# A decoder layer on eight cores: nine changes of order, loads and early products

### Which function is being tuned?

```
h = rms_norm(x, ln1)
rq, rk, rv, rg, aq, ak, av, gr, ga = split(h @ w_in)
ret = group_norm(retention(rotary(rq), rotary(rk), rv)) * silu(rg)
att = dilated windows (128,1), (512,4), (2048,16), three groups of heads,
      joined by their softmax maxima and denominators
x = x + (sigmoid(gr) * (ret @ w_rb) + sigmoid(ga) * (att @ w_ab)) @ w_o
x = x + square(relu(rms_norm(x, ln2) @ w_up)) @ w_down
x = x + sigmoid(x @ w_pg) * (p @ w_pl)          # p: an embedding of 256 per token
y = rms_norm(x, lnf)
```

### What was edited?

The nine parts, in the order of the time at which they act:

- The first tile of x is loaded ahead of the constants, ln1's gain from ScalarE's queue, and the second half of the first value weights only once that tile is there.
- A head's maxima and sums of the middle group lie side by side, so that four loads bring what eight did.
- The product with the values follows one step later, at the head of the next step.
- Three retention projections of chunk 0 (two of values, one of the gate) are done among the last values.
- In the chunk of the sample tokens the state updates stand one projection later.
- The turn of chunk 15's retention follows two blocks later among the branches.
- The last two turns of the MLP's input stand ahead of the fifth block of up products, in place of the third and fourth.
- ScalarE evicts those two turns in the same place, no longer before the first block.
- The embedding comes turned from the host in one load; its transposes and evictions are gone.

```diff
     cv = [din("cv%d" % g, [4, WINS[g], 512]) for g in range(3)]
-    pp = din("pp", [S, 256])
-    psm = din("psm", [4, 256])
+    pp = din("pp", [128, 2 * NT])
     ln1g = din("ln1g", [1, D])
...
     LAG = 7
-    NIT = NU + LAG + 17
+    NIT = NU + LAG + 18
...
     FIRST += [("smV", 0), ("smV", 1)]
+
+    def st_max(g, t):
+        return 32 + 8 * (t // 4) + t % 4 if g == 1 else 32 * g + t
+
+    def st_sum(g, t):
+        return st_max(g, t) + (4 if g == 1 else 16)
...
     SEQ = [0, 1, 2, 3, 4, 5, 16] + list(range(6, 16))
-    EARLY = {80: (0, 0), 82: (0, 1), 85: (1, 0), 87: (1, 1)}
+    EARLY = {80: (0, 0), 82: (0, 1), 85: (1, 0), 87: (1, 1), 95: (0, 2), 100: (0, 3), 104: (0, 4)}
     NCH = 17
...
     wpl = view("wpl", OP + 8256, 2048, BF16).rearrange("p (k n) -> p k n", k=2)
-    pin = views("pp", OP + 12352, 256, BF16, 4)
-    pp_in = sigs("pp_in", 4)
+    pp_in = board.line("pp_in")
     c_wpl = board.line("c_wpl")
...
         return wm[(2 * j + 1) % 6].rearrange("p (k n) -> p k n", k=4)
-
-    PLE_AT = {}
-    for j in range(1, 7):
-        PLE_AT[j] = range(3 * (j - 1), min(3 * j, 17))
...
         for s in range(NIT):
+            h, x_ = value_step(s - 1)
+            if h is not None:
+                pe_values(h, x_)
             h, x_ = value_step(s)
...
                 pe_project(qk_item(s + LEAD))
-            if h is not None:
-                pe_values(h, x_)
             for it in EXTRA[s]:
...
                 pe_ret_turn(n, 0)
-            if n is not None:
+            if n is not None and i >= 0:
                 pe_ret_gemm(n, 2)
...
                 for g in range(3):
                     ins = T.transpose(out=ps[:, b, 16 * g:16 * g + 16], in_=smx[0:16, 128 * g:128 * (g + 1)], identity=identf[0:16, 0:16])
                 ins.then_inc(*pe_mix("smp_u"))
+            if c is not None and c != 16:
+                pe_ret_scores(c, i)
+            if n is not None and i >= 0:
+                pe_ret_gemm(n, 3)
             if c == 16:
                 pe_new_update(0, i)
                 pe_new_update(1, i)
             elif c is not None:
-                pe_ret_scores(c, i)
-            if n is not None:
-                pe_ret_gemm(n, 3)
+                pe_ret_update(c, i)
+            if n is not None and i >= 0:
+                pe_ret_gemm(n, 4)
             if c == 16:
                 pe_new_update(2, i)
                 pe_new_update(3, i)
-            elif c is not None:
-                pe_ret_update(c, i)
-            if n is not None:
-                pe_ret_gemm(n, 4)
             if c is not None and c != 16:
                 pe_ret_out(c, i)
             if n is not None:
...
                     gemm(ps[:, b, 0:w], pairs).then_inc(*pe_gemm(*key))
-                if f == 0 and bi == 1:
+                if f == 0 and bi == 3:
                     pe_ret_back(15, NCH - 1)
...
                     nu += 1
-                    if j == 0 and fi == 0 and bi in (2, 3):
-                        turn_h(13 + bi)
+                    if j == 0 and fi == 0 and bi == 4:
+                        turn_h(15)
+                        turn_h(16)
                     claim(b, ("um", j, fi, bi))
...
                         nd += 1
-            for t in PLE_AT.get(j, ()):
-                rows = rows_of(t)
-                b = 4 + nd % 4
-                nd += 1
-                claim(b, ("pT2", t))
-                pe.wait_ge(*at("pp", t))
-                for c in range(2):
-                    ins = T.transpose(out=bankbf(b)[:, 128 * c:128 * c + rows], in_=pin[t % 4][0:rows, 128 * c:128 * (c + 1)],
-                                      identity=identb[0:rows, 0:rows])
-                bank_of["ple", t] = b
-                ins.then_inc(*pe_dn("ple", t))
...
                     bank_of["pl", u, hf] = b
-                    pe.wait_ge(*at("pT2", u))
+                    pe.wait_ge(*at("pp"))
                     gemm(ps[0:rows, b, :], [(pT2[:, k, tok], wpl[:, k, 512 * hf:512 * (hf + 1)])
...
         g, _ = tiles(u)
-        st = stat[h % 2][:, 32 * g:32 * g + 32]
+        st = stat[h % 2]
         act.wait_ge(*at("max", u))
...
             ins = A.activation(out=probs(u)[:, c:c + nk], in_=sc[u % 3][:, c:c + nk], func=AF.Exp,
-                               bias=st[:, t:t + 1], accum_out=st[:, 16 + t:17 + t])
+                               bias=st[:, st_max(g, t):st_max(g, t) + 1], accum_out=st[:, st_sum(g, t):st_sum(g, t) + 1])
         ins.then_inc(*act_exp("exp", u))
...
+        A.dma_start(out=grow, in_=ln1g[0:1, 0:512]).then_inc(*c_gt("gr", by=16))
+        A.dma_start(out=grow2, in_=ln1g[0:1, 512:1024]).then_inc(*c_gt("gr", by=16))
         for i in range(2):
...
                     act_turn_k2(TURN_AFTER[it])
+            if s in EARLY and EARLY[s][1] >= 2:
+                c, j = EARLY[s]
+                (act_ret_v if j < 4 else act_ret_gate)(c, c, j)
             if s % 20 == 1 and 20 < s < 100:
...
                 act_ret_apply(p, i - 1)
-            if n is not None:
+            if n is not None and i >= 0:
                 act_ret_v(n, i + 1, 2)
...
                                  func=AF.Sigmoid).then_inc(*act_up(("s1", "s2")[j], f, bi))
-                if f == 0 and bi == 1:
+                if f == 0 and bi == 3:
                     act_ret_back(15)
...
                 turned_h(t - 2)
-        turned_h(15)
-        turned_h(16)
         nu = 0
...
                 for bi, (t0, w) in enumerate(NBLK):
+                    if j == 0 and fi == 0 and bi == 4:
+                        turned_h(15)
+                        turned_h(16)
                     act.wait_ge(*at("up", j, fi, bi))
...
                     nu += 1
-            for t in PLE_AT.get(j, ()):
-                rows = rows_of(t)
-                act.wait_ge(*at("ple", t))
-                A.copy(out=pT2[:, :, 128 * t:128 * t + rows],
-                       in_=bankbf(bank_of["ple", t])[:, 0:256].rearrange("p (c n) -> p c n", c=2)[:, :, 0:rows]).then_inc(*act_ev("pT2", t))
             if j:
...
         g, _ = tiles(u)
-        st = stat[h % 2][:, 32 * g:32 * g + 16]
+        st = stat[h % 2]
         dve.wait_ge(*at("bias", g, h))
...
         for t, k, nk, c in runs(u):
-            ins = V.tensor_reduce(out=st[:, t:t + k], in_=sc[u % 3][:, c:c + k * nk].rearrange("p (i k) -> p i k", i=k),
+            ins = V.tensor_reduce(out=st[:, st_max(g, t):st_max(g, t) + k], in_=sc[u % 3][:, c:c + k * nk].rearrange("p (i k) -> p i k", i=k),
                                   axis=AX.X, op=ALU.max, negate=True)
...
+    def bya(ap, s_):
+        return ap[:, 16 * s_:16 * s_ + 16].rearrange("p (r i) -> p i r", r=4)
+
     def dve_merge1(h):
...
         dve.wait_ge(*at("lsi", h))
-        V.tensor_tensor(out=nat(Nm), in0=nat(ml[:, 0:16]), in1=byr(ml[:, 32:48]), op=ALU.min).then_inc(*dve_cmb("n1", h))
+        V.tensor_tensor(out=nat(Nm), in0=nat(ml[:, 0:16]), in1=bya(ml[:, 32:64], 0), op=ALU.min).then_inc(*dve_cmb("n1", h))
         dve.wait_ge(*at("n1", h))
...
         V.tensor_tensor(out=dd[:, 0:16], in0=Nm, in1=ml[:, 0:16], op=ALU.subtract)
-        V.tensor_tensor(out=nat(dd[:, 16:32]), in0=nat(Nm), in1=byr(ml[:, 32:48]), op=ALU.subtract)
+        V.tensor_tensor(out=nat(dd[:, 16:32]), in0=nat(Nm), in1=bya(ml[:, 32:64], 0), op=ALU.subtract)
         V.tensor_tensor(out=dd[:, 32:48], in0=Nm, in1=nm2, op=ALU.subtract).then_inc(*dve_cmb("dd", h))
...
         V.tensor_tensor(out=dd[:, 0:16], in0=ee[:, 0:16], in1=ml[:, 16:32], op=ALU.mult)
-        V.tensor_tensor(out=nat(dd[:, 16:32]), in0=nat(ee[:, 16:32]), in1=byr(ml[:, 48:64]), op=ALU.mult)
+        V.tensor_tensor(out=nat(dd[:, 16:32]), in0=nat(ee[:, 16:32]), in1=bya(ml[:, 32:64], 1), op=ALU.mult)
         V.tensor_tensor(out=dd[:, 32:48], in0=ee[:, 32:48], in1=stat[h % 2][:, 80:96], op=ALU.mult).then_inc(*dve_cmb("dw", h))
...
                 dve_staged(it)
+            h, x_ = value_step(s - 1)
             if h is not None and x_ >= 4 and x_ % 4 == 0:
...
                 V.tensor_copy(out=wst[:, 0:32], in_=ps[:, bank_of["wp", h], 0:32]).then_inc(*dve_cmb("w", h))
-            if s in EARLY:
+            if s in EARLY and EARLY[s][1] < 2:
                 c, j = EARLY[s]
...
         for f in range(2):
+            if f:
+                pool.wait_ge(*at("x", 0))
             G.dma_start(out=wv0[:, :, f, :], in_=w_v[0, :, 2048 * f:2048 * (f + 1)].rearrange("p (k n) -> p k n", k=8)).then_inc(
...
                     pool_scale(20 * h + x_ + 16)
-            if s in EARLY:
+            if s in EARLY and EARLY[s][1] < 2:
                 c, j = EARLY[s]
...
                 G.dma_start(out=wpl, in_=w_pl[:, :].rearrange("p (k n) -> p k n", k=2)).then_inc(*c_wpl("wpl", by=16))
-            for t in PLE_AT.get(j, ()):
-                rows = rows_of(t)
-                if t >= 4:
-                    pool.wait_ge(*at("ple", t - 4))
-                G.dma_start(out=pin[t % 4][0:rows, :], in_=pp[128 * t:128 * (t + 1), :] if t < 16 else psm[:, :]).then_inc(
```

(17 more changed lines are left out.)

### What does the profiler show before the change?

One profiled execution on the slowest core, in us unless ns is written; L12 is line 12 of the kernel. 1 busy time (PEld: TensorE's weight loads), 2 busy tenths in 40 slices (PEclk: granted clock), 3 DMA queues, 4 the chain that ended last, 5 costly groups with the idle time before them and its releaser, 6 DMA issues.

```text
span 1599.6 us, 26533 instructions; the slowest of 8 cores (1577.9 to 1599.6 us)
## 1 busy us (share of the span) xinstructions
PE 1458.6 (91%) x8921; PEld 777.9 (49%) x8921; DVE 830.8 (52%) x1549; ACT 601.0 (38%) x1322; POOL 273.4 (17%) x332
## 2 busy tenths in 40 slices
PE   5999988989569987998999989999999999999997
PEld 3445545555345543444555544554444444444443
DVE  2134437777543554554443436545646646646776
ACT  5555445555104544666222215431121120120564
POOL 2110004233351433444000001100000000000111
PEclk9999998999758998998999999999999999999999
DMA  9452242331462214112712034544998887972112
GB/s 222 113 109 84 90 86 48 66 67 38 94 116 76 74 49 102 34 35 52 154 40 41 1 75 136 106 73 69 155 168 157 171 139 146 203 140 84 53 80 80
DMA packets 62379, 152.91 MB, mean 96 GB/s; under 512 B 14432, under 2 KB 38121, under 8 KB 57256
## 3 DMA queue, kind: packets, MB, share of 16 engines
q0 software_dynamic: 10544, 43.52, 17.9%
q1 hardware_dynamic: 50168, 63.71, 14.0%
q10 hardware_dynamic: 1536, 43.99, 12.8%
HBM read 173.70 MB, written 65.01 MB: 149 GB/s over the span
## 4 chain that ended last, share of the span: by engine, by line
PE 75%; DVE 6%; issue 5%; DMA 4%; ACT 4%; ACTq 2%; SPq 2%; POOL 1%; DVEq 0%; POOLq 0%
PE psum L289 67%; ACTq L266 2%; PE psum L689 1%; DVE sc L1368 1%; SPq L1916 1%; DVE smq L1438 1%; DMA xr<-x 1%; DMA xt<-x 1%; DVE stat L1377 1%; ACT x2T L1285 1%; ACT pr L1123 1%; DMA lscr<-stT 1%; PE psum L658 1%; PE psum L816 1%; DMA ml<-lscr 1%
## 5 line engine op out<-in xcount | busy, mean ns | idle before, releaser
L289 PE MATMUL psum<-h2T,wm 128*128 128x411 bf16 (+1 forms) x1280 | 230.5, 342 | 14.4 <-DVE rT L1625 14.0
L289 PE MATMUL psum<-wm,rT 128*128 128x512 bf16 (+1 forms) x1088 | 240.8, 380 | 0.1
L1616 DVE TENSOR_TENSOR xb<-psum,xb 128x512 f32<-128x512 f32 (+1 forms) x272 | 186.0, 690 | 44.5 <-DVE xb L1616 29.7
L289 PE MATMUL psum<-wr,hT 128*128 128x512 bf16 x768 | 191.4, 398 | 0.5 <-DVE rt L1682 0.5
L289 PEld LDWEIGHTS psum<-h2T,wm 128*128 128x128 bf16 x1280 | 125.0, 98 | 117.1 <-issue 22.8
L1625 DVE TENSOR_TENSOR rT<-psum,rl 128x411 bf16<-128x411 f32 (+1 forms) x160 | 91.8, 585 | 156.5 <-ACT rl L1259 156.5
L289 PEld LDWEIGHTS psum<-wm,rT 128*128 128x128 bf16 (+1 forms) x1088 | 104.5, 97 | 127.2 <-issue 4.9
L289 PE MATMUL psum<-hT,wqk 128*128 128x512 bf16 x640 | 155.1, 388 | 3.0 <-ACT q0T L1091 2.6
L1259 ACT ACTIVATE rl<-psum 128x411 f32<-128x411 f32 (+1 forms) x160 | 79.9, 514 | 160.6 <-PE psum L289 147.9
L289 PE MATMUL psum<-hT,t1w 128*128 128x411 bf16 (+1 forms) x640 | 120.5, 342 | 0.0
L289 PEld LDWEIGHTS psum<-wr,hT 128*128 128x128 bf16 x768 | 73.8, 102 | 82.5 <-issue 14.0
(11 more groups left out here) (216 smaller groups left out, 2019.7 us busy)
## 6 DMA issues: line engine op xcount, KB each, us to landing
ks<-ck ACTq DMA_DIRECT2D x16, 1023.5 KB, 34.6
vs<-cv ACTq DMA_DIRECT2D x16, 1023.5 KB, 29.8
wm<-w_up POOLq DMA_DIRECT2D x8, 1024.0 KB, 38.2
wm<-w_dn POOLq DMA_DIRECT2D x8, 1024.0 KB, 34.2
y<-xb SPq DMA_DIRECT2D x16, 512.0 KB, 2.7
kt<-rk SPq DMA_DIRECT2D x17, 432.0 KB, 3.4
xr<-x SPq DMA_DIRECT2D x14, 512.0 KB, 3.7
wr<-w_ret POOLq DMA_DIRECT2D x6, 1024.0 KB, 16.7
```

Source lines behind the costliest of these rows:

```text
L289: ins = T.matmul(out, lhsT=l, rhs=r, start=(i == 0), stop=(i == n - 1))
L1616: V.tensor_tensor(out=xv, in0=ps[0:rows, bank_of["dn", j, t, hf], :], in1=xv, op=ALU.add).then_inc(*dve_dn("dadd", j, t, hf))
```

### How fast was the old version?

| | |
|---|---|
| time, median of 3 (lowest to highest) | 1603.13 us (1601.12 to 1603.74) |
| the profiled execution: time, span of the slowest core | 1600.66 us, 1599.6 us |
| TensorE busy | 1458.6 us, 91% |
| VectorE, ScalarE, GpSimd busy | 830.8, 601.0, 273.4 us |
| TensorE busy from 200 to 300, 300 to 400, 400 to 500 us | 86.01, 92.06, 64.83 us |
| TensorE busy from 640 to 680, 1000 to 1100, 1100 to 1200 us | 39.74, 99.87, 95.01 us |
| DMA engines' busy share from 1100 to 1200 us | 0.95 |

### What happened to the run time?

Change in run time: -1.8%.

The changed kernel takes 1574.15 us (median; 1573.29 us the fastest) against 1602.12 us: a ratio of 0.9823, 95% interval 0.9804 to 0.9843, or 28 us less. Executions in which one die ran at a visibly lower clock than the other are left out of all ratios here. The profiled execution took 1574.35 us, its slowest core (core 1) 1573.3 us.

The account below looks back on a forecast made before the run. TensorE was taken to bound the kernel, busy 1458.6 of 1599.6 us; gains of 17 + 5 + 4 + 1 + 3 + 2 + 2 = 34 us, a few expected back as other waits, gave 1571 us, range 1557 to 1586.

Parts of the forecast that it names:

- The MLP: MLP rounds: cache copies issued before the down products end, removing six TensorE waits, 14 us; 34 transposes fewer, some 3 us.
- The prediction's way to a slower kernel: MLP: earlier cache copies hold up the weights, six turns losing 9 us each instead of winning 2; about 1625 us, chance 0.03.
- The values a step later: Attention: of TensorE's 24.2 us waiting for turned probabilities, more than half stays in the tail; 5 us of the rest won.
- The early projections: Attention tail: three early projections fill three gaps but uncover the softmax of the sample tokens; 1 us won.
- Four loads in place of eight: Attention: four loads fewer at 0.44 us, 1.8 us per head, on the path at the tail and partly before; 4 us.
- The start: Kernel start: first tokens share their transfer with 2 MB of weights, half now later; of TensorE's 15.7 us wait, 3 us won.
- Chunk 16, the sample tokens: Sample tokens: the gemm moved ahead of TensorE's 4.6 us wait for the masked keys gives 2 us.
- The turn of chunk 15: Branches: turning chunk 15's retention later removes its short wait (12.0 less 10.0 us), 2 us.
- The late turns of the MLP's input: MLP input: turning its last tiles later was expected to give nothing.

### Why was the prediction right, and where it was not?

The prediction was 1571 us, 1557 to 1586, and the kernel took 1574.15 us, 28 us less than before. What decides is the MLP: with the embedding turned on the host as the only change, the kernel takes 1583.98 us, a ratio of 0.9878, or 20 of the 28 us.

**The MLP, taken at 14 us of waits of TensorE for the relus and what VectorE makes of them, and 3 us of transposes: right in mechanism, a little small.** ScalarE's eviction of the turned embedding had kept its seven cache copies back until the down products were done, so that they were issued when the next up products wanted their relus. Held back in the same way in the kernel after, the copies cost 13 us (1586.97 us). The transposes were 2.9 us: with the copies issued first and the transposes left, an undisturbed core took 438.1 us for the MLP, with the embedding turned on the host 435.2. The term was short by some 5 us on the slowest core: behind some of the waits the granted clock fell to 1.2 GHz for a while (behind one of 2.67 us to a mean of 0.83 over 10 us), and the matmuls that follow pay for that as well. After, all cores have 436.0 us for this stretch and the clock stays at 2.4 GHz.

**What the prediction didn't see: the 17 small loads.** Issuing the copies first, with transposes and loads left, would by the waits have given nearly as much; it took 1594.77 us. In a second profiled execution of that kernel TensorE stood 16.8 us for one 64 KB tile of the embedding, which landed 73 us after its issue. The prediction's way to a slower kernel was that the earlier copies hold up loads. A load did come late there, a tile of the embedding and not the weights, though no run shows that it was the copies which held it up. (The 1625 us given for that case are the forecast plus six losses of 9 us; with the six gains of 2 us that would then be missing as well, it comes to some 1637.) The change escapes it, since it has one load, far ahead of its use.

**The values a step later, taken at 5 us in the heads, while scores are still made, and nothing in the tail behind the last scores: the place was wrong.** Turn, copy and values do stay in series in the tail, but a projection put there fills the gap only if it comes between a turn and its values, as it does with the later values. TensorE's wait for the turned probabilities fell from 18.0 to 14.0 us in the tail and from about 6 to 5 in the heads. With the values back in their own step the kernel took 1579.70 to 1585.91 us, 7 to 9 us more than the change in whole, and the tail of the slowest core 76.3 us in place of 70.6.

**The early projections, taken at 1 us in all, since they uncover the softmax of the sample tokens: the cost was larger than thought.** It is a new wait of TensorE of 4.3 us; before, a projection had covered that softmax. ScalarE's timeline after shows what the wait is made of:

```profile
485.11 1.28 ACT L1309 ACT_TABLE_LOAD   x1 [5.47 <-PE psum L288]
486.41 0.60 ACT L1309 ACTIVATE gs<-psum 128x512 f32<-128x512 f32 x1
487.02 1.28 ACT L1182 ACT_TABLE_LOAD   x1
488.32 0.57 ACT L1182 ACTIVATE smq<-psum,sm 16x384 f32<-16x384 f32 x1
```

The third early projection is a gate. Its Silu wants another table than the Exp of the softmax behind it, and two loads of 1.28 us came into the path. The Trainium skill (ScalarE: Activation LUTs, "What ACT_TABLE_LOAD costs") gives some 1283 ns for the load, which this agrees with, and some 1380 ns more of drain for every switch; of that these lines show nothing, since the next activation begins 0.02 us after either load. From the last values to the first branch product the kernel gained 0.6 us in the median of its cores, and three other kernels with the same order there (start put back, values put back, copies held back) 2.5 to 2.8, although three projections of 1.9 us had left that stretch.

**Four loads in place of eight for a head's maxima and sums, taken at 4 us: not tested alone.** The stretch from the first scores to the last attention projection is 283.0 us in place of 286.4 (medians of the cores), and 283.3 with the values put back; that leaves about 3 us for the loads, which no run isolates. The profiled executions bear it out: 279.6 to 283.3 us in the four with four loads, 286.4 to 290.9 in the four with eight.

**The start, taken at 3 us: nothing, perhaps a loss.** The prediction had the first tokens share their transfer with 2 MB of weights; it is two loads of 512 KB, and the second goes out at 5.23 us in place of about 2.3. The first two tiles come 3 us earlier, the third and fifth later. A likely reason, not shown, is that the weights of the second value projection now go out at 15.20 in place of 18.72 us, among the tiles. The first scores begin at 114.8 us in place of 111.8 (medians of the cores). With the old start put back the ratio was 0.9819 against 0.9823, so the time shows no difference.

**Chunk 16, the sample tokens, taken at 2 us: about 1.** The projection moved ahead of the masked keys (kmsk) shortened TensorE's wait for them from 4.6 to 2.8 us. On the slowest core the next wait, for the retention's gated output (ro), grew from 10.0 to 11.0; its chain runs through the store of the sample states. Over all cores the stretch from the transposes ahead of the first wait to the end of the second took 40.6 us in the median, and 41.5 before.

**The turn of chunk 15, taken at 2 us: nothing.** The wait of 2 us that I gave to it was that of chunk 14, ahead of the branches, which the change doesn't move; it is 2.34 us after:

```profile
743.20 1.01 PE L805 MATMUL psum<-identb,ro 128*128 128x128 bf16 x8 [2.34 <-POOL ro L1863]
```

**The late turns of the MLP's input, taken at nothing: a small loss.** On every core TensorE now waits 1.1 us for their eviction, and the MLP takes 436.0 us in place of the 435.2 with the embedding alone. The slowest core after:

```profile
PE psum L288 <- ACT h2T L1233: 1.1, 1, 1.1
```

So the sum of 34 us had one large term that was some 5 us too small, 6 us in the start and the two chunks that were not there, and an attention term that came by another way. That the forecast came within 4 us of the result is partly luck: these errors went in opposite directions.

### What carries over to other kernels?

Look at what an engine's program does behind an eviction that waits long: DMA issues standing there are late by the whole wait and land on the path of the next stage. To move them earlier is not enough if small loads feed TensorE in program order under the same traffic; one early load has room that seventeen just-in-time loads have not. And before a wait is given to an instruction, see in the timeline which tile it waited for, and before an activation is moved, which table is loaded around its new place.

### What did the hardware show that was not expected?

- A load of 64 KB landed some 73 us after its issue on one core, among cache copies; two issued in the same 1.60 us landed 33 and 55 us after theirs.
- Some of the waits at the MLP's boundaries were followed by a stretch at the lower clock, as that of 2.67 us on core 6 (0.83 in the mean over 10 us); on core 0 of the same execution none was. The length of the wait did not decide it: on core 6 the clock fell at the waits of 2.67, 2.03 and 2.28 us, and not at those of 2.62, 2.22 and 2.21. Four cores took some 14 us longer in the MLP than the four others, of which about 9 were waits.
- In each of the two table loads the next activation began 0.02 us after the load's end, and the second load 0.01 us after the activation ahead of it.
